# Projection of a decoder layer: tokens in four pieces of 258 columns over eight PSUM banks, in place of three of 344 over six

### Which function is being tuned?

```python
h = _rmsnorm(x, P['norm_pre_mix']) * (1.0 + sc1) + sh1
proj = h @ P['w_in']                     # (1032 x 1024) @ (1024 x 2560): the part that the change touches
p_rwkv, q, k, v = jnp.split(proj, ...)   # RWKV-7 inputs, and queries, keys, values
y_rwkv, wkv_T, shift_T = _rwkv7(p_rwkv, shift0, wkv0, P)
y_swa, kbuf, vbuf = attend(rope(q), rope(k), v, P['swa_sinks'])
mix = jnp.concatenate([y_rwkv, y_swa], axis=-1) @ P['w_out']
x = x + g1 * _rmsnorm(mix, P['norm_post_mix'])
h2 = _rmsnorm(x, P['norm_pre_ffn']) * (1.0 + sc2) + sh2
ff, conv_T = _conv_ffn(h2, conv0, P)     # up-projection, causal convolution, gate, down-projection
x = x + g2 * _rmsnorm(ff, P['norm_post_ffn'])
```

### What was edited?

Each matmul of the projection takes 258 columns in place of 344, and there are four in place of three for every pair of parts: 8 x 3 x 4 = 96 matmuls and weight loads a chunk. A chunk takes four banks, and the chunks alternate between banks 0 to 3 and 4 to 7. ScalarE's copy reads four banks in one instruction, 1,032 elements as before. Since all eight banks are in use, the wait for the last copy now stands ahead of the transposes of the values. The other stages keep `product` with its three pieces.

```diff
@@ -216,6 +216,14 @@
+        QL = N // 4
+
+        def four(bank_set):
+            return ps[:, 4 * bank_set:4 * bank_set + 4, 0:QL]
+
+        def quarters(ap):
+            return ap.rearrange("p (s t) -> p s t", s=4)
@@ -598,15 +606,23 @@
                 pe.wait_ge(w_lo, n + 1)
                 if n >= 2:
                     pe.wait_ge(proj_out, n - 1)
-                product(n % 2, spl[:, n % 2], XS[:], (lambda k: (h_lo, k + 1)) if n == 0 else None).then_inc(proj_ready, 1)
-
+                for k in range(KD):
+                    if n == 0:
+                        pe.wait_ge(h_lo, k + 1)
+                    for term, (a, b) in enumerate(((0, 0), (0, 1), (1, 0))):
+                        for t in range(4):
+                            mm = nc.tensor.matmul(ps[:, 4 * (n % 2) + t, 0:QL], spl[:, n % 2, a, k * P:(k + 1) * P],
+                                                  XS[:, k, b, t * QL:(t + 1) * QL], start=(k == 0 and term == 0),
+                                                  stop=(k == KD - 1 and term == 2))
+                mm.then_inc(proj_ready, 1)
+
+            pe.wait_ge(proj_out, PC)
             pe.wait_ge(s("rotated"), 5)
             for n in range(2):
                 for i in range(4):
                     mm = nc.tensor.transpose(ps[:, 6 + n, i * P:(i + 1) * P],
                                              PT[:, 19, PO + (4 * n + i) * P:PO + (4 * n + i + 1) * P], ident)
                 mm.then_inc(s("v_turns"), 1)
-            pe.wait_ge(proj_out, PC)
             pe.wait_ge(s("v_turned"), 2)
@@ -1202,7 +1218,7 @@
             def evac(n):
                 act.wait_ge(proj_ready, n + 1)
-                nc.scalar.activation(slices(PT[:, ORDER[n], PO:PW]), three(n % 2), ACT.Copy).then_inc(proj_out, 1)
+                nc.scalar.activation(quarters(PT[:, ORDER[n], PO:PW]), four(n % 2), ACT.Copy).then_inc(proj_out, 1)
```

### Where does the old version spend its time?

One profiled execution on the slowest core, in us unless ns is written; L12 is line 12 of the kernel. 1 busy time (PEld: TensorE's weight loads), 2 busy tenths in 40 slices (PEclk: granted clock), 3 DMA queues, 4 the chain that ended last, 5 costly groups with the idle time before them and its releaser, 6 DMA issues.

```text
span 1567.3 us, 28885 instructions
## 1 busy us (share of the span) xinstructions
PE 1420.3 (91%) x12472; PEld 1315.8 (84%) x12472; DVE 826.1 (53%) x1084; ACT 557.0 (36%) x758; POOL 127.2 (8%) x201
## 2 busy tenths in 40 slices
PE   4799999777688878899789999999999999999995
PEld 1699999544477776599579999999999999999995
DVE  2743232557477778632765454544545454554557
ACT  3321211466365643512653223231322313132245
POOL 0000000000022223012510000000000000000006
PEclk7899999889799999899899999999999999999998
DMA  8432111333100010231321111111111111111114
GB/s 340 134 86 81 41 54 41 113 127 142 55 4 4 3 39 30 83 135 41 122 86 54 41 40 54 52 42 40 54 40 40 54 53 40 40 54 40 41 43 162
DMA packets 38249, 107.61 MB, mean 69 GB/s; under 512 B 5560, under 2 KB 17608, under 8 KB 37248
## 3 DMA queue, kind: packets, MB, share of 16 engines
q1 hardware_dynamic: 38160, 106.30, 19.7%
HBM read 93.29 MB, written 11.40 MB: 67 GB/s over the span
## 4 chain that ended last, share of the span: by engine, by line
PE 75%; DVE 13%; ACT 6%; issue 3%; DMA 2%; POOL 0%; DVEq 0%; SPq 0%; ACTq 0%; POOLq 0%
PE ps L576 46%; PE ps L1094 11%; PE ps L681 4%; DMA raw<-ada 2%; PE ps L1021 2%; PE ps L557 2%; DVE Z L2306 1%; ACT S L1234 1%; PE ps L990 1%; PE ps L638 1%; DVE acc L2340 1%; PE ps L1121 1%; PE ps L1042 1%; ACT PR L1244 1%; PE ps L565 1%
## 5 line engine op out<-in xcount | busy, mean ns | idle before, releaser
L576 PE MATMUL ps<-XS,spl 128*128 128x344 f32 x4680 | 739.4, 320 | 10.2 <-DVE XS L1836 7.4
L576 PEld LDWEIGHTS ps<-XS,spl 128*128 128x128 f32 x4680 | 736.6, 188 | 11.4 <-issue 10.0
L1094 PE MATMUL ps<-act,spl 128*128 128x344 f32 x1440 | 230.8, 320 | 0.8
L1094 PEld LDWEIGHTS ps<-act,spl 128*128 128x128 f32 x1440 | 226.9, 188 | 3.3 <-DVE acc L2340 3.3
L2306 DVE SCALAR_TENSOR_TENSOR Z<-U,par,Z 128x1023 f32<-128x1023 f32 x86 | 110.3, 1283 | 149.1 <-ACT Z L1594 142.4
L1548 ACT ACTIVATE spl<-raw 128x1024 fp32r<-128x1024 f32 x66 | 68.6, 1054 | 282.2 <-PE ps L1094 198.4
L2340 DVE TENSOR_TENSOR acc<-acc,ps 128x1032 f32<-128x1032 f32 x80 | 98.4, 1230 | 112.0 <-PE ps L1094 111.9
L1829 DVE TENSOR_TENSOR spl<-raw,spl 128x1024 fp32r<-128x1024 f32 x26 | 31.8, 1225 | 154.7 <-ACT spl L1195 154.6
L2237 DVE TENSOR_TENSOR spl<-raw,spl 128x1024 fp32r<-128x1024 f32 x66 | 80.6, 1233 | 58.3 <-ACT spl L1548 57.0
L1195 ACT ACTIVATE spl<-raw 128x1024 fp32r<-128x1024 f32 x26 | 27.6, 1061 | 205.5 <-PE ps L576 195.7
L1591 ACT ACTIVATE U<-ps 128x1032 f32<-128x1032 f32 x43 | 44.3, 1029 | 145.4 <-PE ps L576 142.4
(11 more groups left out here) (353 smaller groups left out, 1688.8 us busy)
## 6 DMA issues: line engine op xcount, KB each, us to landing
raw<-ada SPq DMA_DIRECT2D x48, 512.0 KB, 5.5
raw<-up SPq DMA_DIRECT2D x44, 512.0 KB, 3.4
raw<-down SPq DMA_DIRECT2D x22, 512.0 KB, 3.9
raw<-w_in SPq DMA_DIRECT2D x20, 512.0 KB, 3.6
xT<-xT SPq DMA_DIRECT2D x4, 1032.0 KB, 12.2
X<-xT SPq DMA_DIRECT2D x1, 4128.0 KB, 12.9
x_dram<-X SPq DMA_DIRECT2D x3, 1376.0 KB, 6.4
o_y<-acc SPq DMA_DIRECT2D x24, 172.0 KB, 1.9
```

Of the source, the lines that this page charges most:

```text
L576: mm = nc.tensor.matmul(ps[:, 3 * bank_set + t, 0:SL], w[:, a, k * P:(k + 1) * P], x[:, k, b, t * SL:(t + 1) * SL], start=(k == order[0] a ...
L1094: mm = nc.tensor.matmul(ps[:, 3 * (y % 2) + t, 0:SL], w[:, a, k * P:(k + 1) * P], act2[:, f, b, t * SL:(t + 1) * SL], start=(f == 0 and n ...
```

### How long did it take before?

| what | before |
|---|---|
| time, median of 3 runs | 1569.75 us |
| span of the profiled execution | 1567.3 us |
| TensorE busy | 1420.3 us (91%) |
| VectorE busy | 826.1 us (53%) |
| ScalarE busy | 557.0 us (36%) |
| GpSimd busy | 127.2 us (8%) |
| share of the chain that ended last, TensorE | 75% |
| the same, line L576 of the function `product` | 46% |

### What did the forecast say?

The prediction took the projection to be bound by TensorE alone: 0.31 us more a chunk over 19.1 chunks, 6.0 us in sum, against 1569.8 us for no slowdown, gave 1576 us, with 8 chances in 10 for 1570 to 1585.

### What happened to the run time?

The kernel now needs 0.57% more time.

The changed kernel took 1580.33 us (median of 6 runs, 1578.50 to 1580.97) against 1571.70 us for the kernel before in the same series of 6 (1569.01 to 1574.50): a ratio of 1.0057, 95% interval 1.0042 to 1.0072. It is slower by about 8.6 us at the median and 9.0 us by the ratio, which is not the quotient of the two medians (that is 1.0055). In the profiled execution the distance is larger: its span is 1578.7 us against 1567.3 us, and why it is larger is part of what follows.

What follows compares the result with a forecast made beforehand.

Steps and rivals of the forecast that it cites:

- only TensorE's time for a chunk counts: Projection: copies and splits hide under TensorE, which is one unbroken piece of work for 217.94 us.
- the first chunk waits for its activations: Start of the projection: the first chunk waits down to its last block, so only 19.1 chunks pay.
- a granted clock of 1.00: Projection: TensorE and its weight loads are busy in all of the windows at this clock.
- 6.0 us: Projection: the slowdown in sum, from 0.31 us more a chunk over 19.1 chunks.
- the 13 ns: Projection matmuls: 156.3 ns apart against 143.3 ns of streaming; taken as a price of each, so 258 columns take 120.5 ns.
- 0.31 us more: A projection chunk: 96 x 120.5 = 11.57 us against 72 x 156.3 = 11.25 us.
- the forecast's rival: Projection: the 13 ns grow with the columns, a chunk takes as long as before, 1569.8 us; within 0.3% had chance 0.25.
- a load-bound pace: Projection: the weight load could become the limit; taken as hidden, since transposes follow at about 0.11 us, below 120.5 ns.
- the other case: Projection, if weight loads set a floor of 130 ns: the kernel takes some 17 us more than before.
- the moved wait: Behind the projection: costs nothing; value transposes come some 1.1 us later, at 286.3, but ScalarE takes them only at 289.04.

### Why was the prediction right in its direction, and where its sums were off?

**The measured cause.** The forecast was 1576 us, some 6 us slower than before, all of it in the projection; the changed kernel took 1580.33 us and is slower by 8.6 us at the median. The main cause is that the projection, which TensorE alone bounds, takes more of TensorE's time for the same columns. In the profiled executions it grew by 5.64 us (217.94 to 223.58 us): a chunk of 128 features takes 11.60 us in 96 matmuls of 258 columns and took 11.31 us in 72 of 344. Between the two profiled executions there is another part, 5.5 us, of which some 3 us are left in the medians. It arises in the attention and RWKV stages, where the same instructions took 369.9 us and had taken 364.4 us, with VectorE, ScalarE and GpSimd busy as long as before and TensorE 4.9 us longer. The 913.9 us behind them did not move.

**Right: the same columns in more matmuls cost time, with nothing else in the way.** The forecast said that only TensorE's time for a chunk counts, since copies and splits hide under it, and that the first chunk waits for its activations. That held: the projection is one unbroken stretch of TensorE in both. (It read a granted clock of 1.00 in all of its windows; the two inside the projection had it, and the first, with the wait for the activations, had 0.77.) It forecast 6.0 us for it, and 5.64 us came, but the closeness is luck, as the next paragraph shows.

**Off: what the 13 ns are.** It took the 13 ns that a matmul of 344 columns spends beyond 143.3 ns of streaming as a fixed price of each matmul, and so 0.31 us more for 24 more of them. The total came close (0.29 us), the mechanism did not. With two pieces of 512 columns the excess was 18.6 ns; the line through 344 and 512 gives 3.7 ns for each matmul and 0.446 ns for each column where one column a cycle at 2.4 GHz would give 0.417. So of the 13.7 ns that 344 columns measured beyond streaming, some 10 grow with the columns, as the forecast's rival had it, and only 3.7 are a price of the matmul. By that line the 24 extra matmuls cost 24 x 3.7 = 89 ns a chunk, about 1.7 us in the 19.25 chunks of the chain (1,848 matmuls of 96). Four pieces of 256, 256, 256 and 264 columns, or of 260, 260, 260 and 252, bear it out: 11.40 and 11.39 us a chunk, 0.08 to 0.09 us over three of 344.

The other 0.2 us a chunk, about 4 us in the kernel, come from the pieces being 258 columns at 0, 258, 516 and 774. The forecast put nothing for this. A fact of address is in it: every piece of 344 moved by two columns (8 bytes) made each matmul 3.0 ns dearer, 11.52 us a chunk with 72 matmuls, and in the changed kernel's own trace the pieces at 258 and 774, 8 bytes past a multiple of 16, take 122.7 ns and those at 0 and 516 take 119.0. But pieces of 258 that start at 0, 256, 516 and 772 still took 11.53 us, and the changed kernel's own pieces took 11.53 us too when only their order was changed (the three pairs of parts inside each piece). So how the 0.2 us divide between start, width and order stays open; what is shown is that pieces with widths and starts in multiples of four columns do not have them.

The Trainium skill ("TensorE: Matmul & The Clock Gate", Back-to-back issue gap) gives N/2.4 + 2.5 ns from one isolated matmul to the next at the full clock. Its fixed term is near the 3.7 ns of the line here, but the estimates by it, 145.8 ns for 344 columns and 215.8 ns for 512, are below the measured 157.0 and 231.9 ns; an estimate by that page puts the change at 24 x 2.5 ns = 0.06 us a chunk, where 0.29 us were measured.

**Right: the weight load is hidden, with little to spare.** The forecast set a load-bound pace aside on the strength of transposes of 128 columns that follow at 0.11 us. A set of three pieces of 300 columns and one of 132 took 525 ns, which leaves 113 ns for the 132; the loads were never less than 108 ns apart. 258 columns at 120.8 ns are above that. (Its price for the other case was off: at a floor of 130 ns the kernel would take 17 us more than the forecast, and 1.23 us x 19.1 chunks = 23.5 us more than before, where it said 17 us more than before.) The same page of the Trainium skill (LDWEIGHTS) gives columns / 1.2, 107 ns for 128 weight columns, and the trace agrees with its 108 ns.

**Right: the moved wait is free.** With three pieces in banks 0 to 2 and 4 to 6 and the wait where the change puts it, the kernel took 1.0002 (0.9987 to 1.0017) of the time of the kernel before, and the copy to VA came 3.8 us behind the last chunk as before, since it waits for the token shift.

**Missed: the stages behind it.** The forecast's sum has no term for them. Their TensorE work is short bursts between ScalarE and VectorE steps, and the clock changes level among them: 32 sample-score matmuls took 1.7 us from first to last start in one execution and 3.2 us in the other. In the fourteen profiled executions of this study, all with these stages unchanged, the way from the copy to VA to the output projection took from 363.0 us (granted clock 0.92) to 376.8 us (0.88). The kernel before alone scatters from 1567 to 1578 us, with a correlation of -0.81 between time and clock over 12 runs and of -0.89 over 29 more. Part of it seems to go with the moment at which these stages start: matmuls that nothing needs, 36 of them for 5.7 us, slowed the kernel before by 8.8 us at the median (7.1 us, 4.7 to 9.4, by the ratio), and 18 for 2.8 us by 5.2 us (4.4 us, 2.5 to 6.3). So a mere delay of the same length costs as much as the change does, within the noise, and the 3 us of the changed kernel's 8.6 us that lie outside the projection need no cause in the changed lines. That they come from the moment of the start is argued, and not shown beyond the noise. It is not in proportion to the delay: with two pieces of 512 columns, whose projection is 3 us shorter, nothing was gained (ratio 0.9998); with pieces of 344 moved by two columns the kernel was 4.1 us slower for 4.1 us of projection, and with 260, 260, 260 and 252 columns 5.6 us slower at the median for 1.5 us. Which start times are good was not mapped.

The Trainium skill (the same page, Part 1 on the clock gate) says that the point at which the clock changes varies from run to run with the phase at the start of a kernel. The scatter of one unchanged kernel, 1567 to 1578 us, is in line with it, but no run here shows such a phase.

### What carries over to other kernels?

Where float32r matmuls with a weight load each fill TensorE, prefer few wide pieces, and give them widths and starts that are multiples of four columns (16 bytes): here 258 columns four times cost 11.60 us a chunk and 260, 260, 260, 252 cost 11.39 us for the same columns and count. Keep every piece well above the time of a weight load (108 ns for 128 weight columns here). When a stage of short TensorE bursts follows, compare stage by stage and over many runs: a few us at the end may be its clock and not the change, and the one execution that was profiled may lie at either side of the median.

### What did the runs show that was not expected?

- With six pieces of 172 columns the granted clock stayed at 0.50 through the whole projection though TensorE was busy without a gap from 100 us to its end at 669 us, and each matmul took 213.3 ns; the kernel took 1955.2 us. The cause of the low clock is open. With one piece of 132 columns in four the clock was 1.00 and a chunk 12.61 us.
- Matmuls of float32r data at 2.4 GHz take 7% more than one cycle for a column (0.446 ns), and pieces of 344 columns read from 8 bytes further on took 3.0 ns more each.
- The same 96 matmuls of 258 columns took 11.60 us a chunk in one order and 11.53 us in another.
- The kernel before, unchanged, moves by some 10 us between runs, in step with a mean granted clock between 0.957 and 0.963.
